# Attention inside a two-layer encoder: the value products of a step are placed in fewer slots of the matmul order

## The diff under test

```diff
                 order = alternate(scores_now, turns, -1)
+                slots = [j for j in range(parts) if j + 1 == parts or order[j + 1][0]]
+                slots = [j for j in slots if j >= SKIP] or slots[-1:]
                 for j in range(parts):
                     if order and order[j][0]:
                         turn(t_it, t_s, order[j][1])
                     elif order:
                         score(it, s, order[j][1])
-                    if weighing:
-                        k0, k1_ = (lo + (hi - lo) * max(j + d - SKIP, 0) // max(parts - SKIP, 1) for d in range(2))
-                        if j + 1 == parts:
-                            k1_ = hi
+                    if weighing and j in slots:
+                        k0, k1_ = (lo + (hi - lo) * (slots.index(j) + d) // len(slots) for d in range(2))
                         if k1_ > k0:
                             weigh(w_it, w_g, k0, k1_)
```

## What the kernel has to compute

```python
q, k, v, gate = jnp.split(proj[..., :4 * ATTN_WIDTH], 4, axis=-1)
cum = jnp.cumsum(jax.nn.log_sigmoid(f_logit), axis=1).transpose(0, 2, 1)
q = heads(q) * (Dh ** -0.5); k = heads(k); v = heads(v)
for blk in range(S // Q_BLOCK):                       # 16 blocks of 128 queries
    q0 = blk * Q_BLOCK; q1 = q0 + Q_BLOCK
    s = jnp.einsum("bhqd,bhkd->bhqk", q[:, :, q0:q1], k[:, :, :q1])
    s = s + cum[:, :, q0:q1, None] - cum[:, :, None, :q1]
    causal = (q0 + jnp.arange(Q_BLOCK))[:, None] >= jnp.arange(q1)[None, :]
    p = jax.nn.softmax(jnp.where(causal, s, -jnp.inf), axis=-1)
    outs.append(jnp.einsum("bhqk,bhkd->bhqd", p, v[:, :, :q1]))
return jnp.einsum("bse,ed->bsd", o * jax.nn.silu(gate), w_out)
```

## Where the time went without the edit

| | before |
|---|---|
| time, median of 3 runs (us) | 2429.84 (2429.21 to 2431.21) |
| profiled execution: time / span (us) | 2430.31 / 2428.5 |
| TensorE (PE) matmul busy | 2377.7 us, 98% |
| TensorE weight load busy | 2046.7 us, 84% |
| VectorE (DVE) busy | 1355.0 us, 56% |
| ScalarE (ACT) busy | 1121.2 us, 46% |
| GpSimd (POOL) busy | 616.3 us, 25% |
| mean granted TensorE clock | 0.995 of full |
| value products, high half (line 783) | 1152 matmuls, 315.5 us busy, 296 ns each |
| turns (line 763) | 2176 matmuls, 340.6 us busy, 274 ns each |
| scores (lines 749, 750) | 640 matmuls each, 277.8 and 233.7 us busy |

### Profiler output for the unedited kernel

The page is one execution under the profiler, slowest core; times in us unless marked ns, Lnnn a source line. Parts: engine busy times, 40 slices in busy tenths (PEclk is TensorE's granted clock), DMA queues, the critical chain, the costliest instruction groups (busy, mean ns, idle before and its releaser), DMA issues. The chain is left out here.

```text
span 2428.5 us, 36529 instructions
## 1 busy us (share of the span) xinstructions
PE 2377.7 (98%) x13441; PEld 2046.7 (84%) x13441; DVE 1355.0 (56%) x2766; ACT 1121.2 (46%) x2036; POOL 616.3 (25%) x717
## 2 busy tenths in 40 slices
PE   8999999999999999999999999989999999999998
PEld 7888889999887888888888888877888888887787
DVE  4232112111014888888888888836544566667633
ACT  2131111101115888888888888832014465657300
POOL 0000000000001455554555554525430000000343
PEclk9999999999999999999999999999999999999999
DMA  6525444232126454566544566266533453447672
GB/s 200 141 75 140 114 121 122 105 122 104 65 90 150 98 117 110 119 138 136 119 117 110 121 137 138 89 204 207 180 122 98 141 160 126 136 136 248 222 256 82
DMA packets 221258, 328.78 MB, mean 135 GB/s; under 512 B 17420, under 2 KB 144716, under 8 KB 215260
## 3 DMA queue, kind: packets, MB, share of 16 engines
q1 hardware_dynamic: 220568, 325.91, 47.2%
q0 software_dynamic: 512, 0.53, 0.1%
HBM read 199.89 MB, written 126.48 MB: 134 GB/s over the span
## 5 line engine op out<-in xcount | busy, mean ns | idle before, releaser
L926 DVE TENSOR_TENSOR at_pl<-at_tps,at_ph 128x512 fp32r<-128x512 f32 (+3 forms) x640 | 371.1, 605 | 16.0 <-ACT at_ph L849 16.0
L849 ACT ACTIVATE at_ph<-at_tps 128x512 fp32r<-128x512 f32 (+3 forms) x640 | 319.1, 537 | 125.7 <-PE at_tps L763 117.7
L324 ACT ACTIVATE pa_stg<-pa_ps 128x512 fp32r<-128x512 f32 (+1 forms) x128 | 76.5, 598 | 635.9 <-PE pa_ps L252 635.9
L763 PE MATMUL at_tps<-ident,at_probs 128*128 128x128 f32 x2176 | 340.6, 274 | 8.5 <-DVE at_pl L926 7.2
L783 PE MATMUL at_ops<-at_ph,at_val 128*128 128x256 f32 (+1 forms) x1152 | 315.5, 296 | 0.2 <-DVE at_pl L926 0.2
L839 ACT ACTIVATE at_probs<-at_probs,at_least 128x128 f32<-128x128 f32 (+15 forms) x256 | 308.0, 1203 | 0.1
L252 PE MATMUL pa_ps<-pa_xh,pa_wh 128*128 128x512 f32 x768 | 300.3, 391 | 3.4 <-DVE pa_wl L377 3.4
L252 PE MATMUL pa_ps<-pa_xh,pa_wl 128*128 128x512 f32 x768 | 299.4, 390 | 0.0
L252 PE MATMUL pa_ps<-pa_xl,pa_wh 128*128 128x512 f32 x768 | 299.3, 390 | 0.0
L783 PE MATMUL at_ops<-at_pl,at_val 128*128 128x256 f32 (+1 forms) x1152 | 294.9, 282 | 0.0
L749 PE MATMUL at_sps<-at_k,at_q 128*128 128x512 f32 (+3 forms) x640 | 277.8, 434 | 10.3 <-DVE at_probs L918 7.8
(11 more groups left out here) (184 smaller groups left out, 4624.8 us busy)
## 6 DMA issues: line engine op xcount, KB each, us to landing
at_q<-q_halves SPq DMA_DIRECT2D x45, 512.0 KB
at_k<-k_halves SPq DMA_DIRECT2D x45, 512.0 KB
q_halves<-pa_stg SPq DMA_DIRECT2D x32, 512.0 KB, 3.8
k_halves<-pa_stg SPq DMA_DIRECT2D x32, 512.0 KB, 3.7
v_halves<-pa_stg SPq DMA_DIRECT2D x32, 512.0 KB, 2.8
y_gated<-re_work SPq DMA_DIRECT2D x32, 512.0 KB, 3.1
at_val<-v_halves SPq DMA_DIRECT2D x15, 1024.0 KB, 17.3
pa_wst<-in_attn_w_in SPq DMA_DIRECT2D x14, 1024.0 KB, 7.1
```

Source lines behind the costliest of these rows:

```text
L324: nc.scalar.activation(out, source(kind, s), func, scale=scale).then_inc(evac_h, 1)
L763: mm = nc.tensor.transpose(tps[c % TB][:, k, :], probs[s % ROWS][:, t0:t0 + P], ident[:, :])
L849: nc.scalar.activation(ph[g % 2][:, j * PB:j * PB + n, i % 2 * P:(i % 2 + 1) * P], tps[c % TB][:, 0:n, :], ACT.Copy).then_inc(high_out, 1)
L926: nc.vector.tensor_tensor(pl[g % 2][at], tps[c % TB][:, 0:n, :], raw(ph[g % 2][at]), ALU.subtract)\
```

## Timing with the edit

Change in run time: +0.20%.

The changed kernel takes 2435.52 us in the median (2431.42 to 2438.5), the kernel before on the same chip 2430.61 us: 4.9 us more, ratio 1.0020, 95% interval 1.0013 to 1.0026. It is slower by a small, real amount, at the edge of the 0.2% that the prediction called "within".

The account below looks back on a forecast made before the run. In steps 8 to 15 of each head VectorE was taken to set the pace, with TensorE almost level. Moved tiles summed to near zero, plus about 1 us for thinner margins, giving 2431 us, range 2424 to 2442.

Parts of the forecast that it names:

- steps 11 and 15 end as before: Steps 11 and 15 of each head on TensorE: the change moves no key tile behind their last scores; no cost given.
- the moved tile of steps 8 to 10 and 12 to 14: On TensorE, one key tile (0.24 us) goes behind the last scores; score stall lengthens, next step begins later, sum near zero.
- Paid in full: Rival: margin already used up in most heads, each moved tile costs 0.24 us, 23 us in all, 2453 us; slower overall 0.32.
- thin margins: Places where VectorE's margin for the next step's scores is thinner: 32 at some 0.04 us, about 1 us added, an estimate.
- the margin of the first scores: Step 9: first scores end at 1291.33, VectorE starts on them at 1291.67; 0.34 us, 0.10 after the change.
- the neighbourhood itself: TensorE's order around turns: turns followed by scores or by products cost the same.

## Afterwards

### Why the time stayed in the range and the cause was missed

The forecast was 2431 us with no measurable change as the likeliest case; the kernel took 2435.52 us beside 2430.61 before. That lies in the stated range of 2424 to 2442, but the small loss is real, about five times the 1 us that the forecast had added, and the forecast's account of the chain missed its main cause. The range held because it was wide: the term of some 3.5 us that made most of the loss is not in the forecast's sum.

- **Main cause: the last turn of step 15 comes one key tile later, and ScalarE hands the delay on.** In step 15 the change puts 2 2 2 key tiles where 1 1 1 1 2 were, so four instead of three stand ahead of the last turn. ScalarE's last high half of the step and the exponential behind it start 0.25 us later (the exponential 2.59 instead of 2.34 us behind VectorE's first read of scores in the step). ScalarE is then busy without a gap for over 11 us, VectorE's low halves wait for its high halves, and TensorE's value products of step 3 of the next head start 0.23 us later. VectorE's idle time ahead of its low halves grew from 16.0 to 19.5 us. With step 15 alone changed, a head took 52.22 us against 52.01 before, which is 3.4 us over 16 heads; with step 15 put back and all else changed it took 52.05. With two more tiles ahead of that turn than in the change a head took 52.77 us and the kernel 2441.58; with two fewer than in the change it took 52.00 us and the kernel 2430.54 (beside 2430.55 before).
- **The failed step: "steps 11 and 15 end as before" was taken to mean that they cost nothing.** The statement about their end on TensorE is true. But a turn in the middle of the step is the input of ScalarE, and it moved. The forecast weighed only TensorE against VectorE and left the third engine out. ScalarE's waits for turns stood in the trace of before, 0.82 and 0.45 us in step 15, directly ahead of over 11 us without idle time. The two together were the sign that a delay of the turn would be kept. The waits alone are no such sign: turns of steps 9 to 14 came later as well, ScalarE's exponentials with them by up to 0.48 us (step 11), and those steps kept their length but for 0.05 us in step 9.
- **Right: the moved tile of steps 8 to 10 and 12 to 14 is all but free.** The forecast held that the longer score stall and the later start of the next step vanish in VectorE's backlog. The stall of the third scores in step 8 grew from 0.35 to 0.58 us, TensorE's waits for score banks from 7.4 to 11.7 us in total, and step 8 stayed at 2.70 us. Paid in full these tiles would have made 23 us. The growth in TensorE's wait list, 4.3 us, resembles the loss of 4.9 us by coincidence: with step 15 put back that wait is still 12.0 us, while a head is back at 52.05 us; with step 15 alone changed it is 7.8 us, while a head takes 52.22.
- **Right in size, for a small term: thin margins.** The forecast set aside about 1 us, as 32 places at 0.04 us, without naming the places. Step 9 became 0.05 us longer (2.96 to 3.01), 0.8 us over 16 heads: one place in each head, so the agreement in size is in part luck. The forecast read the margin of the first scores as 0.34 us. The part that can be used is smaller: VectorE, when it waits for scores, starts some 0.13 us behind the end that the trace gives for the matmul, so only about 0.2 us were free, less than the 0.24 us of a tile. The first scores of step 10 show it: they end 0.33 us ahead of VectorE's read before and 0.13 after. The Trainium skill (Perfetto Trace Analysis, "Summary: the profiler window per engine type") says that the end of a TensorE instruction in the profile is an estimate and that the passing on of semaphores is hidden from it; the 0.13 us here agrees.
- **Right: the neighbourhood itself is free.** The forecast said that a turn followed by scores costs the same as one followed by products. The kernel that has one, one and four key tiles in step 15, the last turn behind two of them, still lets scores follow directly on every turn, and ties with the kernel before, ratio 1.0003 (0.9994 to 1.0011).

The Trainium skill (Perfetto Trace Analysis, "Optimization Strategy") says that the most contended engine can change within a kernel and that gaps are to be traced within each regime. The trace agrees: the steps that VectorE paces kept their length (steps 10 to 15 together 24.33 us before, 24.35 after), and by step 3 of the next head TensorE and ScalarE's chain were within 0.1 us of each other.

### What to carry to other kernels

When work is moved within one engine's order, list every result that another engine consumes in that stretch and ask of each whether it comes later, even where the stretch as a whole ends at the same time. A result that comes later costs nothing if its consumer has a backlog, or if the consumer is idle again before anyone waits for what it makes of it. It costs nearly its full delay if the consumer is idle waiting for it, has a long stretch without gaps behind it, and an engine waits at the end of that stretch. Compare traces by the length of a repeating unit (a head, a step) measured at one fixed instruction: here it resolved 0.05 us per head, where the times of two kernels 1.7 us apart had overlapping intervals.

### What the runs showed of the hardware that was not expected

- The wait list of an engine with pipelined instructions understates waits: TensorE's product in step 3 began 0.49 us behind the score matmul instead of 0.24, and no idle time is marked: the earlier matmul is shown as busy until 1331.40, which hides all but 0.09 us of it.
- VectorE's first read of a step's scores starts no sooner than 0.13 to 0.15 us behind the modelled end of the scores that it waits for (steps 1, 3 and 4 before, steps 9 and 10 after, medians of 14 heads).
